# Second block's head loop: the order of VectorE, ScalarE and GpSimd work within one pass

### What is the reference?

```python
def second_block(x, ...):
    xn = rmsnorm(h, norm_mix_g[l])
    q_a, k_a, v_a, q_b, f_b, i_b, og_b, g_a, g_b = split_cols(xn @ w_in[l])
    y_a = moba_attention(q_a, k_a, v_a, positions) @ w_br_attn[l]     # rope, causal softmax
    y_b = hgrn2(q_b, f_b, i_b, og_b, lb_all[l], hgrn_norm_g[l]) @ w_br_hgrn[l]
    merged = sigmoid(g_a) * y_a + sigmoid(g_b) * y_b
    ...
# hgrn2, one head:
    qh = silu(q) * dk ** -0.5;  f = lb + (1 - lb) * sigmoid(f);  kh = 1 - f;  b = cumsum(log f)
    a[t, s] = sum_d qh[t, d] * kh[s, d] * exp(b[t, d] - b[s, d])      # for s <= t
    o[t] = sum_s a[t, s] * v[s]
```

### Which lines change?

VectorE's list for a pass is put in another order: level products 4 and 5 and `gather0` come ahead of the queries' `rope2`; products 7 and 8 come ahead of the keys' `rope2`; `gather2` comes right behind `gather1`; in the second half the last products come ahead of the attention's last maxima. ScalarE's exponentials and GpSimd's differences are moved to suit. The number of operations stays as it is; a count of semaphore steps per pass is corrected.

```diff
--- before.py
+++ after.py
@@ -169,7 +169,7 @@
 BODY[('vector', 'heads1')] = {'bank_full4': 4, 'dve_step': 79, 'bank_read4': 4, 'bank_full6': 4, 'conv_ready': 2}
 BODY[('vector', 'up1')] = {'tap0': 8, 'dve_step': 8, 'gate_act': 4}
 BODY[('vector', 'cumulate')] = {}
-BODY[('vector', 'heads2')] = {'tanh_ready': 4, 'decay_ready': 16, 'bank_full2': 2, 'dve_step': 24, 'bank_full7': 4, 'bank_read7': 4, 'bank_full3': 4, 'bank_read3': 2, 'bank_full4': 4, 'bank_read4': 4}
+BODY[('vector', 'heads2')] = {'tanh_ready': 4, 'decay_ready': 16, 'bank_full2': 2, 'dve_step': 24, 'bank_full7': 4, 'bank_read7': 4, 'bank_full3': 4, 'bank_read3': 4, 'bank_full4': 4, 'bank_read4': 4}
 BODY[('vector', 'up2')] = {'gate_act': 4, 'dve_step': 4}
 BODY[('gpsimd', 'up1')] = {'act_ready0': 2, 'hidden_high': 4, 'act_ready1': 2}
 BODY[('gpsimd', 'heads2')] = {'decay_ready': 16}
@@ -1351,17 +1351,17 @@
                 decay(4)
                 decay(5)
                 copy2(6, k_r[:, 0, :])
+                decay(6)
+                cross_decay(i, 0)
                 copy2(7, k_r[:, 1, :])
                 ahead2(3)
-                decay(6)
-                cross_decay(i, 0)
+                decay(7)
+                decay(8)
                 hold(sc, bank_full[6], n.now(bank_full[6]))
                 copy2(8, vA[:, 0, :])
                 copy2(9, vA[:, 1, :])
                 exps2(0)
                 ahead2(4)
-                decay(7)
-                decay(8)
                 hgrn_output(i, 0)
                 copy2(10, gates[:, i * 2, 0:SEQ], fn=ACT.Tanh, scale=0.5)
                 turned2()
@@ -1371,9 +1371,9 @@
                 copy2(11, gates[:, i * 2 + 1, 0:SEQ], fn=ACT.Tanh, scale=0.5)
                 turned2()
                 exps2(2)
-                ahead2(5)
                 decay(13)
                 cross_decay(i, 1)
+                ahead2(5)
                 copy2(12, gates[:, i * 2 + KB, 0:SEQ], fn=ACT.Tanh, scale=0.5)
                 output2(i, 0)
                 turned2()
@@ -1856,6 +1856,7 @@
                 ve.tensor_copy(amat[:, 2, :], ps[:, 7, P:2 * P]).then_inc(bank_read[7], 1)
                 n.before(bank_read[7])
                 n.before(bank_full[3])
+                n.before(bank_read[3])
 
             def rope2(x, bank):
                 ve.wait_ge(bank_full[bank], n.next(bank_full[bank]))
@@ -1903,21 +1904,21 @@
                 level(i, 0, 2)
                 level(i, 0, 3)
                 low_v("heads2", i, 4)
-                rope2(q_r, 2)
-                gather0()
                 level(i, 0, 4)
                 level(i, 0, 5)
-                low_v("heads2", i, 5)
-                rope2(k_r, 2)
+                gather0()
+                rope2(q_r, 2)
                 level(i, 0, 6)
                 cross_level(i, 0)
+                low_v("heads2", i, 5)
+                level(i, 1, 7)
+                level(i, 1, 8)
+                rope2(k_r, 2)
                 gather1()
+                gather2()
                 maxima2(0)
-                gather2()
                 normalise2()
                 low_v("heads2", i, 6)
-                level(i, 1, 7)
-                level(i, 1, 8)
                 maxima2(1)
                 normalise2()
                 gather0()
@@ -1925,12 +1926,12 @@
                     level(i, 1, x)
                 maxima2(2)
                 normalise2()
+                level(i, 1, 13)
+                cross_level(i, 1)
                 low_v("heads2", i, 7)
                 maxima2(3)
+                normalise2()
                 gather1()
-                level(i, 1, 13)
-                cross_level(i, 1)
-                normalise2()
                 gather2()
                 low_v("heads2", i, 8)
                 silu2(i, 14, 0, tanh_o[:, 0, :], og[:, i * 2, :])
@@ -2116,7 +2117,7 @@
             gp.wait_ge(pool_step, n.next(pool_step))
             with gp.Fori(0, 4) as i:
                 n.enter("heads2", i)
-                for x in (0, 1, "low 2", 2, 3, "low 3", 4, 5, "low 4", 6, "low 5", 7, 8, "low 6", 9, 10, 11, 12, 13,
+                for x in (0, 1, "low 2", 2, 3, "low 3", 4, 5, 6, "low 4", 7, 8, "low 5", 9, 10, "low 6", 11, 12, 13,
                           "low 7", "low 8", "low 9"):
                     if isinstance(x, str):
                         low_g("heads2", i, int(x[4:]))
```

### Where does the old version spend its time?

One profiled execution on the slowest core, in us unless ns is written; L12 is line 12 of the kernel. 1 busy time (PEld: TensorE's weight loads), 2 busy tenths in 40 slices (PEclk: granted clock), 3 DMA queues, 4 the chain that ended last, 5 costly groups with the idle time before them and its releaser, 6 DMA issues.

```text
span 1281.4 us, 24256 instructions
## 1 busy us (share of the span) xinstructions
PE 1185.6 (93%) x8692; PEld 1115.3 (87%) x8692; DVE 791.5 (62%) x1330; ACT 570.6 (45%) x1074; POOL 598.5 (47%) x407
## 2 busy tenths in 40 slices
PE   4899999999989999998789899898989989999996
PEld 3889999898879999997778889797869979999996
DVE  5683847576457777557665767666474814666543
ACT  4544544454145665335535445453413534444432
POOL 3556666660036666433544537363201604666641
PEclk9989999999999999998889999998989999999998
DMA  7323444444225444532332323333225405545540
GB/s 299 132 99 134 146 148 146 149 144 156 99 107 183 169 165 167 188 139 80 119 132 98 133 84 130 113 103 127 98 99 197 169 30 197 187 176 194 183 147 33
DMA packets 26012, 179.37 MB, mean 140 GB/s; under 512 B 2784, under 2 KB 3936, under 8 KB 4448
## 3 DMA queue, kind: packets, MB, share of 16 engines
q1 hardware_dynamic: 25664, 177.29, 38.8%
q10 hardware_dynamic: 288, 1.26, 0.3%
HBM read 177.49 MB, written 1.05 MB: 139 GB/s over the span
## 4 chain that ended last, share of the span: by engine, by line
PE 75%; DVE 12%; issue 7%; ACT 4%; DVEq 1%; DMA 1%; ACTq 0%; SPq 0%
PE ps L532 41%; PE ps L474 11%; PE ps L766 9%; PE ps L831 2%; PE ps L600 2%; ACT parts L1010 2%; PE ps L499 2%; DVE work L1728 1%; DVE work L1729 1%; DVE ps L1571 1%; PE ps L572 1%; DVE parts L404 1%; PE ps L824 1%; DVE rinv L1479 1%; PE ps L796 1%
## 5 line engine op out<-in xcount | busy, mean ns | idle before, releaser
L404 POOL TENSOR_TENSOR parts<-ring,parts 128x1024 fp32r<-128x1024 f32 x184 | 448.2, 2445 | 487.9 <-ACT parts L1010 487.9
L532 PE MATMUL ps<-x_high,parts 128*128 128x256 f32 (+2 forms) x3040 | 416.6, 286 | 5.3 <-DVE parts L404 4.2
L532 PEld LDWEIGHTS ps<-x_high,parts 128*128 128x128 f32 x3040 | 385.1, 190 | 18.2 <-issue 8.4
L404 DVE TENSOR_TENSOR parts<-ring,parts 128x1024 fp32r<-128x1024 f32 x112 | 258.9, 2313 | 159.9 <-ACT parts L1010 159.9
L1010 ACT ACTIVATE parts<-ring 128x1024 fp32r<-128x1024 f32 x296 | 295.9, 1049 | 116.3 <-PE ps L766 68.5
L532 PE MATMUL ps<-x_low,parts 128*128 128x256 f32 (+2 forms) x1520 | 217.3, 286 | 0.0
L532 PEld LDWEIGHTS ps<-x_low,parts 128*128 128x128 f32 x1520 | 199.3, 192 | 0.0
L1571 DVE SCALAR_TENSOR_TENSOR ps<-glu,table_sb,ps 128x256 f32<-128x256 f32 x232 | 93.3, 481 | 0.6 <-DVE ps L1571 0.3
L766 PE MATMUL ps<-act_high,parts 128*128 128x256 f32 x704 | 88.5, 283 | 2.6 <-DVE parts L404 2.6
L766 PEld LDWEIGHTS ps<-act_high,parts 128*128 128x128 f32 x704 | 86.1, 191 | 2.9 <-DVE parts L404 2.8
L2051 POOL TENSOR_TENSOR sq<-sq 128x256 f32<-128x256 f32 (+1 forms) x18 | 18.0, 997 | 126.2 <-ACT sq L987 126.2
(11 more groups left out here) (271 smaller groups left out, 1554.8 us busy)
## 6 DMA issues: line engine op xcount, KB each, us to landing
ring<-weights SPq DMA_DIRECT2D x166, 1024.0 KB, 4.8
table_sb<-table ACTq DMA_DIRECT2D x1, 1102.0 KB, 6.2
res<-h_in SPq DMA_DIRECT2D x4, 272.0 KB, 6.3
act<-mem SPq DMA_DIRECT2D x1, 1024.0 KB, 12.6
out<-xT SPq DMA_DIRECT2D x1, 1024.0 KB, 4.7
work<-positions ACTq DMA_DIRECT2D x1, 128.0 KB, 3.4
```

The source lines that it names most:

```text
L404: eng.tensor_tensor(parts[:, LOW - HIGH + p, cols], ring[:, slot, cols], parts[:, p, cols].bitcast(F32), ALU.subtract)\
L532: mm = pe.matmul(out, left(k), right(k), start=step_ == 0 and k == 0, stop=step_ == 2 and k == KB - 1)
```

### How long did it take before?

| what | value |
|---|---|
| time, median of 3 runs (lowest to highest) | 1281.53 us (1281.38 to 1281.65) |
| profiled execution: its time, its span | 1283.23 us, 1281.4 us |
| TensorE matmul busy | 1185.6 us (93%) |
| VectorE busy | 791.5 us (62%) |
| ScalarE busy | 570.6 us (45%) |
| GpSimd busy | 598.5 us (47%) |
| 785 to 858 us (one pass): TensorE busy of 73.00 us | 67.46 us |
| the same stretch: VectorE, ScalarE, GpSimd busy | 48.54, 35.23, 35.73 us |
| the same stretch: granted TensorE clock, share of full | 0.98 |

### What was predicted before the run?

TensorE was taken to bound the loop, its gaps being waits for VectorE. Savings of 6.5 + 2.4 + 0.6 us of waits and 4 us of clock made 13.5 us, so 1268 us, range 1260 to 1279 us.

### Did it help?

Change in run time: -0.47%.

The changed kernel takes 1275.63 us (median of 5, 1274.98 to 1276.36) where the kernel before takes 1281.53 us: a ratio of 0.9953 with a 95% interval of 0.9941 to 0.9965. That is 5.9 us less, not 13.5, and within the forecast range of 1260 to 1279 us. The profiled execution took 1275.63 us and its span is 1273.8 us.

What follows compares the result with a forecast made beforehand.

Steps and rivals of the forecast that it cites:

- The first wait: TensorE's wait before the score products of levels 2 to 5, for the last level product: taken away, saving 6.5 us.
- the way in which the kernel might become slower: Keys' rotation and first attention scores wait for VectorE's longer queue: about 5 us per pass lost, 1288 us; slower: chance 0.09.
- exponentials and differences keep up, as ScalarE and GpSimd have much idle time: ScalarE's and GpSimd's work in the loop keeps up with the new order; no time was charged for it.
- The second wait: First head's values wait 5.8 us for the gathered matrix: 1.3 us left per pass, 5.2 in all, saving 0.6 us.
- The third wait: Last level's scores wait 2.4 us for products, which now come ahead of low half and maxima: all saved.
- The clock: TensorE's matmuls behind the first wait run slowly; without it 1 us per pass comes back, 4 us in all.

### Why was the prediction right in direction and wrong in size?

**The outcome.** The reordering made the kernel 5.9 us faster, 1281.53 to 1275.63 us, where 13.5 us were forecast; direction and range held, the size did not. The main cause of the measured gain is that four waits of TensorE for VectorE went, 19.9 us in the four passes, and a new one of 12.9 us took in most of what they freed. In all TensorE's waits fell from 19.9 to 13.2 us and its busy time from 256.7 to 255.4 us. The prediction counted 9.5 us of waits as won and no new one; the two errors go opposite ways, so that the time lay in the range is partly luck.

**The first wait, for level products 4 and 5 (6.5 us): gone, as forecast, with less to spare.** The prediction had these products follow VectorE's low half at once and be ready nearly two microseconds early. They did follow it, but were ready 0.5 us early (789.2 us, with TensorE there at 789.75): the last key product took 2.47 us where others took 0.49, because GpSimd's half of a low part ran beside it.

**The step that failed: the keys' rotation was given no wait.** The queries' rope now stands behind the products and a gathering, and the sum put what this costs at nothing; it appeared only as the way in which the kernel might become slower, at about 5 us per pass. It cost 12.9 us, 3.2 per pass, before TensorE's rotation of the keys. Of the 3.2 us, 2.0 are a collision: the rope's last addition took 2.71 us instead of 0.69 while GpSimd's half of the next chunk ran. With that one GpSimd instruction held back until the rope was done, and VectorE's order untouched, the addition took 0.69 us, the wait 1.2 us, and the kernel 1266.17 us. The remaining 1.2 us need both the place in the queue and an earlier collision of the same kind, the 2 us on the key product: with both GpSimd halves held back the wait was zero and the kernel took 1265.03 us. Moving the rope ahead of the gathering, so that it fits between two GpSimd halves, gave 1265.66 us, again without that wait. What led to the missing term is "exponentials and differences keep up, as ScalarE and GpSimd have much idle time": they kept up, but GpSimd, idle for half of the time, stops a VectorE operation that reads two SBUF tensors until its own instruction is through, and the change had put its long ones beside VectorE's short and urgent ones. With the same VectorE order up to the rope, but GpSimd's and ScalarE's lists of before, the key product took 0.28 us, the addition 0.69 us, and the rotation waited 0.6 us in all four passes together. One way out was not tried: of the rope's three operations only the first reads the PSUM bank that the rotation overwrites, and it ended at 791.26 us, before TensorE came at 791.64 us, but the kernel signals the bank as free only behind the third.

**The second wait, for the gathered matrix (7.7 us in the loop, 5.2 us forecast to stay): gone.** The forecast saving of 0.6 us took 1.3 us left in each of four passes from a wait of 5.8 us that was read from three; with four passes on both sides it would have been 2.5 us. The wait went by two things together: the last gathering was moved up, and TensorE came no earlier than before, held by the new wait. Where the rotation's wait was cut to 1.2 us per pass or gone and TensorE came earlier, 5.8 to 7.0 us of it stayed, near the forecast. Moving the last gathering ahead of the maxima in the old kernel, with nothing else, removed this wait too and made the kernel 13.7 us slower (1295.22 us): TensorE ran 1.93 us earlier into a wait for the second head's level products, 13.5 us in four passes where it had been 2.8. The change avoids this by making those products earlier. The prediction did not count the 2.8 us that went there.

**The third wait, for the last level's products (2.4 us forecast): gone, as forecast;** in the whole loop it had been 2.9 us.

**The clock (4 us forecast to come back, 1.3 us of busy time came).** The forecast took 1 us for each pass, from one pass in which eight matmuls behind the first wait took 2.69 us. In another pass of the kernel before, the eight behind the same wait of 1.64 us took 1.51 us, and there was nothing to win there. In the changed kernel the new wait brought its own slow stretch: in one pass 3.2 us of wait were followed by 5.3 us at a granted clock of 0.50, and in all four the next eight matmuls took about 2.7 us instead of 1.5. With the wait cut to 1.2 us the loop's clock was 0.99 instead of 0.95 and its busy time 248.8 us instead of 255.4: 6.6 us, more than the 1.5 us that the sum of the waits fell by.

**Where the gain comes from.** Two moves were tried alone in the old kernel, and neither carries it: the products and the first gathering ahead of the rope gave 1282.72 us, no difference; the last gathering gave 1295.22 us. With the products and the first gathering put back behind the rope and all else kept, the kernel took 1271.99 us, faster than the full change. Which of the other moves matter most was not tried one by one, and no run put GpSimd's or ScalarE's list back alone.

### What carries over to other kernels?

When an operation is taken off the path of a tightly interleaved queue, walk on to the next wait of the same engine and ask what it will find there; in this loop both waits that were removed alone came back at the next one, and larger: 9.0 us for 6.5, and 10.7 us for 7.7. Count waits over all passes of a loop and list every one, also those that seem small. Before an order is changed, note which operations of VectorE run beside long ones of GpSimd: where two long halves ran side by side VectorE's took 1.35 us longer, a short urgent operation beside one took 2.0 to 2.2 us longer. When a wait of TensorE is priced, look at the matmuls behind it as well, in every pass: they may run at half clock, or not.

### What did the runs show of the hardware?

- VectorE's 128x1024 subtraction took 1.23 us with no GpSimd half beside it and 2.58 us beside GpSimd's of the same shape, which took 2.40 us. A 128x128 product went from 0.28 to 2.47 us, a 128x512 addition from 0.69 to 2.71 us. The 128x512 product of a PSUM and an SBUF tensor was not held up: with the rope put back ahead of the products it ran from 785.50 us in 0.69 us, inside a GpSimd half that lasted from 784.57 us for 2.38 us, while the next product, of two SBUF tensors, took 1.28 us.
- In the pass shown the one that started first ran through: GpSimd's half, started at 791.36 us while a rope product was running, took 2.83 us instead of 2.43, and the addition behind that product then waited it out. A GpSimd difference of 128x128, started at 784.82 us inside VectorE's half, took 1.03 us where others took 0.40 to 0.47.
- TensorE's granted clock was 0.50 in the 5.3 us after a wait of 3.22 us, and the matmuls behind that wait were as slow in all four passes. After waits of 1.20 us in the same place eight matmuls took 1.51 us, full speed, in the pass shown; in the first pass of that run they took 2.69 us. In the kernel before, the 6.4 us behind the wait of 1.93 us for the gathered matrix ran at 0.73 in the first pass, without a wait at the next scores, and at 1.00 in the third, with one of 1.42 us there. So the length of the wait alone does not settle it, and these runs do not show what else does. The slow stretch cost nothing there: TensorE began the next scores 6.4 us behind the first matmul on the gathered matrix either way.
